# Output-projection weights prepared in the mLSTM blocks instead of the input projection, softmax scaling on GpSimd, one vector add moved

**Trace summary.** How to read it: one execution, slowest core, us unless ns; L and a number is a source line. 1 busy time by engine, 2 the same in 40 slices (tenths; PEclk the granted TensorE clock), 3 DMA queues, 4 the chain that set the end, 5 groups by cost and what they waited for, 6 DMA issues and landing times.

```text
span 1038.9 us, 13303 instructions
## 1 busy us (share of the span) xinstructions
PE 1018.2 (98%) x4933; PEld 842.0 (81%) x4933; DVE 725.7 (70%) x1153; ACT 499.7 (48%) x940; POOL 38.2 (4%) x64
## 2 busy tenths in 40 slices
PE   5999999999999999999999999999999999999997
PEld 4888888888888888878888888888888888888885
DVE  5352566661465567998777777777777788995796
ACT  7632545454453324665445454454454643444573
POOL 5020100000120000000000000000000000000000
PEclk9999999999999999999999999999999999999999
DMA  8126443430642224233232232231220999035104
GB/s 226 43 72 138 129 150 128 137 122 2 250 157 81 81 81 142 70 113 102 71 105 68 81 102 62 81 102 62 94 90 32 366 353 373 30 99 196 41 1 163
DMA packets 113249, 124.54 MB, mean 120 GB/s; under 512 B 13842, under 2 KB 81544, under 8 KB 113184
## 3 DMA queue, kind: packets, MB, share of 16 engines
q1 hardware_dynamic: 111648, 120.34, 36.0%
q0 software_dynamic: 1536, 3.34, 1.4%
HBM read 95.32 MB, written 28.34 MB: 119 GB/s over the span
## 4 chain that ended last, share of the span: by engine, by line
PE 95%; DVE 3%; ACT 1%; DMA 1%; issue 0%; SPq 0%; DVEq 0%
PE pz L1873 19%; PE pz L2170 7%; PE pz L2172 7%; PE pz L2171 7%; PE pd L2171 6%; PE pd L2172 6%; PE pd L2170 6%; PE pd L2191 4%; PE pd L2193 4%; PE pd L2194 4%; PE pz L2191 3%; PE pz L2193 3%; PE pz L2194 3%; PE pd L2099 3%; PE pd L2101 3%; PE pd L2100 3%
## 5 line engine op out<-in xcount | busy, mean ns | idle before, releaser
L1049 ACT ACTIVATE ws_hi<-raw 128x512 fp32r<-128x512 f32 x88 | 52.9, 626 | 103.5 <-PE pz L2172 48.0
L1873 PE MATMUL pz<-h_hi,w_hi 128*128 128x512 f32 x304 | 99.1, 399 | 3.0 <-DVE h_lo L1249 2.9
L1873 PE MATMUL pz<-h_lo,w_hi 128*128 128x512 f32 x304 | 96.7, 391 | 0.0
L1873 PE MATMUL pz<-h_hi,w_lo 128*128 128x512 f32 x304 | 96.3, 389 | 0.0
L2170 PE MATMUL pz<-ht_hi,ws_hi 128*128 128x512 f32 x240 | 93.7, 390 | 1.1 <-DVE u L1652 0.8
L2172 PE MATMUL pz<-ht_hi,ws_lo 128*128 128x512 f32 x240 | 93.4, 389 | 0.0
L2171 PE MATMUL pz<-ht_lo,ws_hi 128*128 128x512 f32 x240 | 93.4, 389 | 0.0
L2170 PE MATMUL pd<-ht_hi,ws_hi 128*128 128x512 f32 x200 | 77.8, 389 | 0.0
L2171 PE MATMUL pd<-ht_lo,ws_hi 128*128 128x512 f32 x200 | 77.8, 389 | 0.0
L2172 PE MATMUL pd<-ht_hi,ws_lo 128*128 128x512 f32 x200 | 77.8, 389 | 0.0
L1669 DVE SCALAR_TENSOR_TENSOR gate<-u,vec,gate 128x1023 f32<-128x1023 f32 (+1 forms) x44 | 56.5, 1284 | 19.4 <-ACT gate L1091 18.6
(11 more groups left out here) (298 smaller groups left out, 2452.1 us busy)
## 6 DMA issues: line engine op xcount, KB each, us to landing
raw<-in_w_up SPq DMA_DIRECT2D x48, 512.0 KB, 5.1
b<-in_w_down SPq DMA_DIRECT2D x49, 256.0 KB, 6.9
act_rows<-gate SPq DMA_DIRECT2D x22, 512.0 KB, 2.7
a<-act_rows SPq DMA_DIRECT2D x44, 256.0 KB, 4.6
raw<-in_w_in SPq DMA_DIRECT2D x14, 512.0 KB, 5.4
x_in<-in_x SPq DMA_DIRECT2D x8, 512.0 KB, 5.9
wo_hi_rows<-wo_new_hi SPq DMA_DIRECT2D x8, 512.0 KB, 2.6
wo_lo_rows<-wo_new_lo SPq DMA_DIRECT2D x8, 512.0 KB, 3.6
```

The lines of the kernel that those rows point to most:

```text
L1049: nc.scalar.activation(ws_hi[m][:, :, :], summand(p, i), ACT.Copy).then_inc(s["ws_hi_made"], 1)
L1873: ins = mm(dst[:, h * HALF:(h + 1) * HALF], w[:, c], v[:, h * HALF:(h + 1) * HALF], start=first, stop=last)
```

**Starting point.**

- median of 3 runs: 1041.29 us (1040.58 to 1041.36)
- profiled execution: 1040.58 us, span 1038.9 us
- granted TensorE clock, mean: 0.998
- PE / DVE / ACT / POOL busy: 1018.2 (98%) / 725.7 (70%) / 499.7 (48%) / 38.2 us (4%)
- DMA: 124.54 MB, read 95.32, written 28.34

**Reference program.**

```python
h = rmsnorm(x, norm1_g)
z = h @ w_in + b_in                       # 1024 x 2312
att = window_sink_attention(aq, ak, av, sinks)      # chunks of 64, window 128, 8 heads
ml = sigmoid(mo) * mlstm_chunkwise(silu(conv(mq, mk)), mv, mi, mf)
x = x + concat(rmsnorm(att, g_att), rmsnorm(ml, g_ml)) @ w_out
h = rmsnorm(x, norm2_g)
u = causal_dwconv(h @ w_up, w_conv, b_conv)         # w_up 1024 x 5632
gate, up = split(u)
x = x + (silu(gate) * up) @ w_down
out = rmsnorm(x, final_g)

# in window_sink_attention
lse = logaddexp(logsumexp(scores), sink)
probs = exp(scores - lse)
out = einsum(probs, v_band)
```

**Modification.** It has three parts. (1) The tiles of `w_out` are no longer split in blocks 7 to 14, stored and reloaded. They are loaded into `raw`, the two staging buffers of the input projection, and split one to an mLSTM block: `wo_high(i)` on ScalarE after `ml_gate_keep(i)` (the last after `mix_high(0)`), `wo_low(i)` on VectorE between `ml_out(i)` and `ml_carry(i + 1)`. They are written straight to their place. (2) The division by the softmax sum is done on the probabilities, by GpSimd, ahead of their transposition, instead of on the attention output, by VectorE. (3) The first `add_22` of the up-projection, `add_22(0)`, moves from before the loop over tiles to its place in the first iteration, behind the sums and splits of tile 1. The semaphore that tells of a cleared buffer at the start is split in two.

```diff
-WO_BLOCK = 7
@@ sync
-            def load_wo(k): ...
-            def store_wo(k): ...
-                if 0 <= b - WO_BLOCK - 3 < NK:
-                    store_wo(b - WO_BLOCK - 3)
-                if 0 <= b - WO_BLOCK - 1 < NK:
-                    load_wo(b - WO_BLOCK - 1)
-
-            sp.wait_ge(s["z_done"], ZT + 1)
-            for u in range(2):
-                sp.wait_ge(wo_stored[u], 32 * (NK // 2))
             for k in range(NK):
-                for dst, src in ((wo_hi, wo_hi_d), (wo_lo, wo_lo_d)):
-                    sp.dma_start(dst[:, k, :].bitcast(F32), src[k * P:(k + 1) * P, :]).then_inc(wo_loaded[0], 16)
-
+                if k < 2:
+                    sp.wait_ge(s["z_split"], ZT + k)
+                else:
+                    sp.wait_ge(s["wo_split"], k - 1)
...
+                    sp.dma_start(raw[:, (k + 1) % 2, :], w_out_d[r:r + P, :]).then_inc(wo_loaded[(k + 1) % 2], 16)
...
-            sp.wait_ge(s["z_split"], ZT + 1)
+            sp.wait_ge(s["wo_split"], NK)
             load_gate(0)
             load_gate(1)
@@ gpsimd
+            for n in range(NC):
+                _, kw = keys(n)
+                pool.wait_ge(s["att_summed"], 3 * n + 3)
+                p = probs[:, n % 2, :, 0:kw]
+                nc.gpsimd.tensor_tensor(p, p, inv[:, n % 2, :].unsqueeze(2).to_broadcast([P, 4, kw]), ALU.mult)\
+                    .then_inc(s["att_scaled"], 1)
@@ scalar
             def wo_high(k):
-                nc.scalar.activation(wo_new_hi[u][:, :], wo_raw[u][:, :], ACT.Copy, scale=gain)\
+                nc.scalar.activation(wo_hi[:, k, :], raw[:, (k + 1) % 2, :], ACT.Copy, scale=gain)\
                     .then_inc(s["wo_hi_made"], 1)
...
-                if 0 <= b - WO_BLOCK < NK:
-                    wo_high(b - WO_BLOCK)
...
                 if i < NT - 1:
+                    wo_high(i)
                     if i >= 1:
                         ml_square(i - 1)
                         ml_root(i - 1)
...
             mix_high(0)
+            wo_high(NK - 1)
@@ vector
             def att_sum(n):
...
-                if n >= 4:
-                    dve.wait_ge(s["att_kept"], n - 3)
-                nc.vector.reciprocal(inv[:, n % 4, :], total1[:, u, :]).then_inc(s["att_summed"], 2)
+                if n >= 2:
+                    dve.wait_ge(s["att_scaled"], n - 1)
+                nc.vector.reciprocal(inv[:, u, :], total1[:, u, :]).then_inc(s["att_summed"], 2)
             def att_keep(n):
-                dve.wait_ge(s["att_summed"], 3 * n + 3)
-                nc.vector.tensor_tensor(zq[:, n, :, :], bank[7][:, 0:256].rearrange("p (j d) -> p j d", j=4),
-                                        inv[:, n % 4, :].unsqueeze(2).to_broadcast([P, 4, HD]), ALU.mult)\
+                nc.vector.tensor_copy(zq[:, n, :, :],
+                                      bank[7][:, 0:256].rearrange("p (j d) -> p j d", j=4))\
                     .then_inc(s["att_kept"], 1)
...
-                    if half == 1 and 0 <= b - WO_BLOCK < NK:
-                        wo_low(b - WO_BLOCK)
...
                 ml_out(i)
+                wo_low(i)
                 if i + 2 < NT:
                     ml_carry(i + 1)
...
             turned_low(3, 4)
             sum_low(0, 3)
-            add_22(0)
 
             for i in range(FT):
...
-                if i:
-                    add_22(i)
+                add_22(i)
                 if i + 1 < FT:
                     sum_low(i + 1, 4)
@@ tensor
             def turn_probs(n):
-                pe.wait_ge(s["att_exped"], n + 1)
+                pe.wait_ge(s["att_scaled"], n + 1)
...
             def out_project(i, beside):
-                if i == 0:
-                    pe.wait_ge(wo_loaded[0], WO_COUNT[NK - 2] + 32 * NK)
...
+                        if n == 0:
+                            pe.wait_ge(s["wo_split"], k + 1)
```

More of the change, by code:

```diff
@@ L141 @@
 for _k in range(NK):
-    _loads[_k % 2] += 32 if _k < 4 else 16
-    WO_COUNT[_k] = _loads[_k % 2]
-WO_BLOCK = 7
+    _loads[(_k + 1) % 2] += 32 if _k < 4 else 16
+    WO_COUNT[_k] = _loads[(_k + 1) % 2]
 def hymba_kernel(nc, x, norm1_g, w_in, b_in, w_qk_conv, b_qk_conv, attn_sinks, g_att_out, g_ml_out,
@@ L171, in hymba_kernel @@
     x1_d = nc.dram_tensor("x1_rows", (S, D), F32, kind="Internal").ap()
-    wo_hi_d = nc.dram_tensor("wo_hi_rows", (D, D), F32, kind="Internal").ap()
-    wo_lo_d = nc.dram_tensor("wo_lo_rows", (D, D), F32, kind="Internal").ap()
     act_d = nc.dram_tensor("act_rows", (F, S), F32, kind="Internal").ap()
@@ L194, in hymba_kernel @@
         wo_lo = at(8, "wo_lo", [NK, D], F32R)
-        wo_raw = [at(30 + 2 * u, f"wo_raw{u}", [D]) for u in range(2)]
-        wo_new_lo = [at(30 + 2 * u, f"wo_new_lo{u}", [D], F32R) for u in range(2)]
-        wo_new_hi = [at(31 + 2 * u, f"wo_new_hi{u}", [D], F32R) for u in range(2)]
         z = at(16, "z", [ZT, S])
@@ L313, in hymba_kernel @@
         total1 = sb("total1", [P, 2, 4])
-        inv = sb("inv", [P, 4, 4])
+        inv = sb("inv", [P, 2, 4])
         den = sb("den", [P, 2, 4])
@@ L341, in hymba_kernel @@
             x_squared x_rooted x_rstd x_scaled x_turned h_hi_made h_lo_made
-            gate_w_spread z_hi_made z_split z_done z_evac
+            gate_w_cleared gate_w_spread z_hi_made z_split z_done z_evac
             gi_ready f_abs f_exp f_ln row_step inter_made floor_made rows_stored rows_spread
@@ L346, in hymba_kernel @@
             wo_hi_made wo_split
-            att_scored att_topped att_exped att_summed att_v_turned att_v_made
+            att_scored att_topped att_exped att_summed att_scaled att_v_turned att_v_made
             att_p_turned att_p_made att_done att_kept att_squared dve_step
@@ L363, in hymba_kernel @@
         wo_loaded = [sem(f"wo_loaded{i}") for i in range(2)]
-        wo_stored = [sem(f"wo_stored{i}") for i in range(2)]
         x1_stored = [sem(f"x1_stored{i}") for i in range(NT // 2)]
@@ L449, in _ @@
             load_x(range(NT // 2))
[L452 to L472, removed]
             for b in range(1, ZT + 1):
@@ L487, in _ @@
                     load_x(range(NT // 2, NT))
-                if 0 <= b - WO_BLOCK - 3 < NK:
-                    store_wo(b - WO_BLOCK - 3)
-                if 0 <= b - WO_BLOCK - 1 < NK:
-                    load_wo(b - WO_BLOCK - 1)
-            sp.wait_ge(s["z_done"], ZT + 1)
-            for u in range(2):
-                sp.wait_ge(wo_stored[u], 32 * (NK // 2))
-            for k in range(NK):
-                for dst, src in ((wo_hi, wo_hi_d), (wo_lo, wo_lo_d)):
-                    sp.dma_start(dst[:, k, :].bitcast(F32), src[k * P:(k + 1) * P, :]).then_inc(wo_loaded[0], 16)
+            for k in range(NK):
+                if k < 2:
+                    sp.wait_ge(s["z_split"], ZT + k)
+                else:
+                    sp.wait_ge(s["wo_split"], k - 1)
+                if k < 4:
+                    kv, a = k // 2, k % 2
+                    for pp in range(2):
+                        r = (kv * 4 + 2 * pp + a) * HD
+                        sp.dma_start(raw[pp * HD:(pp + 1) * HD, (k + 1) % 2, :], w_out_d[r:r + HD, :])\
+                          .then_inc(wo_loaded[(k + 1) % 2], 16)
+                else:
+                    r = 512 + (k - 4) * P
+                    sp.dma_start(raw[:, (k + 1) % 2, :], w_out_d[r:r + P, :]).then_inc(wo_loaded[(k + 1) % 2], 16)
             def up_tile(c):
@@ L673, in _ @@
                                     base=0, pattern=[[-1, P]], channel_multiplier=1).then_inc(s["const_made"], 1)
-            nc.gpsimd.memset(raw[:, 0, :], 0.0).then_inc(s["mem_made"], 1)
+            nc.gpsimd.memset(raw[:, 0, :], 0.0).then_inc(s["gate_w_cleared"], 1)
             nc.gpsimd.memset(fold[:, :], 0.0).then_inc(s["mem_made"], 1)
@@ L707, in _ @@
             pool.dma_start(sinks[:, :], attn_sinks[0, :].partition_broadcast(P)).then_inc(s["small_loaded"], 16)
-            pool.wait_ge(s["mem_made"], 8)
+            pool.wait_ge(s["mem_made"], 7)
             nc.gpsimd.memset(reset[:, 0:S:P], 0.0).then_inc(s["const_made"], 1)
@@ L809, in z_keep @@
                     act.wait_ge(s["row_step"], ROW_NEGMAX)
-                    for u in range(2):
-                        act.wait_ge(wo_stored[u], 32 * (NK // 2))
                 if j < AK:
@@ L880, in wo_high @@
             def wo_high(k):
-                u = k % 2
-                act.wait_ge(wo_loaded[u], WO_COUNT[k])
+                act.wait_ge(wo_loaded[(k + 1) % 2], WO_COUNT[k])
                 gain = column("g_att", k) if k < 4 else column("g_ml", k - 4)
-                nc.scalar.activation(wo_new_hi[u][:, :], wo_raw[u][:, :], ACT.Copy, scale=gain)\
+                nc.scalar.activation(wo_hi[:, k, :], raw[:, (k + 1) % 2, :], ACT.Copy, scale=gain)\
                     .then_inc(s["wo_hi_made"], 1)
@@ L1231, in spread_gates @@
                 dve.wait_ge(s["gate_w_loaded"], 16)
-                dve.wait_ge(s["mem_made"], 4)
+                dve.wait_ge(s["gate_w_cleared"], 1)
```

(10 more changed lines are left out.)

**Estimate beforehand.** PE alone was to set the input projection's pace; in the mLSTM stage PE was full and VectorE's chain as long. 1041.3 + 9.7 (mLSTM splits) + 1.7 (moved add_22) gave about 1052.5 us, range 1048.5 to 1057.

**Effect.** The edit cost 0.58% of the run time.

| | before | after |
|---|---|---|
| median | 1041.29 us (1040.58 to 1041.54) | 1046.63 us (1046.47 to 1047.72) |
| ratio | | 1.0058, interval 1.0045 to 1.0072 |
| profiled execution, its span | 1040.58, 1038.9 us | 1046.44, 1044.7 us |

A forecast was written before the change was run, and what follows sets the result against it.

The forecast's parts named there:

- The direction: Whole kernel: slower than before, chance 0.94; same 0.03, faster 0.03.
- the two places of the loss: mLSTM stage, 9.7 us for the w_out splits; up-projection, net 1.7 us for the first add_22.
- The relief in the input projection: Input projection: PE alone sets the pace, so removing eight splits and the DRAM round trip gains nothing.
- The scaling on GpSimd is free: Input projection: GpSimd scaling has two half blocks, about 15 us, to finish in and should cost nothing.
- The splits cost 9.7 us in the mLSTM stage: mLSTM stage: 6.4 us in blocks 1 to 5, 2.5 us in block 0, 0.8 us in block 6.
- a full 1.28 us on each of blocks 1 to 5: mLSTM blocks 1 to 5: a split between ml_t and the state lengthens each by 1.28 us, 6.4 us.
- this mechanism: mLSTM block 0: ScalarE's table load and a small root hold wo_high back, costing 2.5 us.
- block 6 at 0.8 us: mLSTM block 6: the split falls partly into a wait for mix_hi, costing 0.8 us; the last is hidden.
- the upper end of my range: mLSTM stage: idle PE time might lower the granted clock and add several us; range up to 1057 us.
- The moved add_22 costs 1.7 us: Up-projection: PE waits 2.5 us for the first add_22, 0.8 us given back next tile, net 1.7 us.
- The strongest case for the other side: VectorE slack absorbs the splits, lighter projection load shaves a little, ending at 1040.5 us; chance of faster 0.03.

**Why the prediction was wrong.**

The main cause of the 5.3 us is that the splits of w_out moved from a stage where nobody waited for VectorE and ScalarE into the mLSTM stage. There ScalarE is held up by a table load in block 0, and VectorE has next to no time to spare from block 4 on. With that part alone the kernel took 1045.35 us against 1041.29 us, 4.1 us more, and the mLSTM stage grew from 33.4 to 38.1 us. The direction was forecast and the two places of the loss too. The time, 1052.5 us with a range from 1048.5, was too high by 5.9 us.

**The relief in the input projection is worth nothing: right.** VectorE's busy time between 30 us and the end of that stage fell by 6.3 us (112.93 to 106.61) and ScalarE's by 7.1 us (107.74 to 100.60), yet TensorE did not wait for them before and worked the stage off in the same time after. The 17 MB less DMA traffic bought nothing either: no matmul had waited for the reload.

**The scaling on GpSimd is free: right.** It takes 1.99 us a chunk, and two kernels that differ in it alone took 1045.35 and 1045.47 us.

**The splits cost 9.7 us in the mLSTM stage: wrong, 4.4 us.** The step that failed is the one that laid a full 1.28 us on each of blocks 1 to 5, 6.4 us in all, because "there is next to no slack". These five blocks grew by 0.25, 0, 0.22, 0.97 and 0.96 us, 2.4 us in all (the last as measured where the granted clock stayed at 1.00 through that block). I had taken VectorE's order ml_t, state, ml_p for one that ends in the next sum on TensorE. It does not: the ml_p written behind `ml_out(i)` is that of the block after next, and the sum of block i + 1 uses the one written a round earlier. The rows that I rested on spoke against it: ml_p ended at 282.42 (281.67 and 0.75), and the sum had started at 282.15. So the sum does not stand behind that end, and VectorE had idle time in blocks 0 to 4. The trace had it in plain sight, above those rows:

```profile
279.88 0.16 DVE L1486 SCALAR_TENSOR_TENSOR den<-pz,gates_t 128x4 f32<-128x4 f32 x1 [1.15 <-PE pz L2064]
```

VectorE sat idle 1.15 us before its first operation in blocks 1 to 4, and not at all before that of a later block. The split of a block fills the idle time ahead of the next block's first operation, so those of blocks 1 to 3 found 1.15 us for their 1.28 us. With the low splits cut to a sixteenth in blocks 1 to 3, the stage became only 0.7 us shorter, 0.5 us of it the clock's; by my reasoning it would have been 3.6 us. The 4.4 us are made up so:

- 1.2 us in block 0. ScalarE's table load (1.28 us) and the small root stand ahead of the first high half, and VectorE waits 1.09 us for it. With that high half put ahead of the table load, on top of the kernel with the moved add put back, TensorE's third state product came 1.25 us sooner and the kernel took 1043.26 us instead of 1045.47 us, 0.5 us of it because the granted clock stayed up at the end of the stage. I had this mechanism, but sized it at 2.5 us, since I added the split itself to the wait. The Trainium skill, page "ScalarE activation tables: per-element evaluation and per-set limits", section "What a function is on this engine", gives 1283 ns between two functions in different sets; the trace agrees, with 1.28 us.
- About 0.5 us in blocks 1 to 3. With the splits of these blocks cut, 0.2 us of it went away, in block 3. The 0.25 us in block 1 stayed with its low split cut, and what causes it is not shown.
- About 2.2 us from block 4 on: 0.97 and 0.96 us in blocks 4 and 5, and 0.3 us behind them. The norm scaling of the first two row tiles and the first mix_low share VectorE's queue there, and behind the splits of blocks 4 and 5 no idle time is left to fill. In block 4 the split adds 1.19 us from its start to the next one, and the two scalings of zq took 0.80 us where they had taken 1.02 us, which leaves the 0.97 us. With the low splits cut in blocks 4 to 6, the stage was 2.2 us shorter, some 1.7 us of it beyond the clock. I had block 6 at 0.8 us and nothing behind it.
- 0.5 us of low clock. TensorE waits 1.8 us for VectorE, and then the granted clock is 0.50, the lower level of 1.2 GHz, for some 3 us. In that stretch a group of four small transposes takes 0.85 us, from its start to the next one's, instead of 0.44 us. My forecast had no term for the clock; the upper end of my range left room for it. Most of this hides behind VectorE: with twelve idle transposes in the wait the clock stayed at 1.00 and the stage was 0.54 us shorter.

The Trainium skill, page "TensorE: Matmul & The Clock Gate", section "Part 1: The HAM clock gate", has the array fall back to its lower level when it has been idle and says that the monitor's timing runs free of the kernel. The traces agree that it can fall after a wait. The wait alone did not decide it here: the same 1.8 us wait had the low clock behind it in three profiled executions and full clock in two.

**The moved add_22 costs 1.7 us: too high, 1.0 us.** TensorE lost 2.9 us at the product that needs it, more than the 2.5 us forecast, in part because that product had started at 434.17 before and not at the 434.4 of my forecast. But 1.8 us came back in place of 0.8 us. I counted only the longest of the waits in that tile: the kernel before had a second one, of 0.2 us, and small gaps between its products. Over the 60 matmuls in question the kernel before took 15.50 us and the changed one 13.69 us. Putting the add back alone brought 1046.63 to 1045.47 us. The price is not fixed: in two profiled kernels, those with low splits cut, the granted clock fell after this same wait, where TensorE is the limit, and the stretch took another 1.6 and 2.8 us.

The strongest case for the other side, that the splits would be absorbed, was half true: they are absorbed, but for 0.2 us, in blocks 1 to 3 and not around them. Left open is the share, in the time behind block 5, between VectorE's queue and ScalarE's, whose high half now also stands ahead of mix_hi; no kernel changed ScalarE alone there.

**What to carry to other kernels.**

Before you lay the cost of a new operation on a loop's period, find the idle time of its engine in that loop; the row where the engine waits shows it, and only what exceeds it is paid. Then follow each result to the round that uses it, since with operands made a round ahead the queue's order is not the chain. Look at the first and last rounds on their own: here a table load and the work of the next stage sit there, and 3.4 of the 4.4 us were paid in block 0 and from block 4 on.

**What was not expected of the hardware.**

A wait of 1.8 to 2.8 us on TensorE can be followed by a granted clock of 0.50, and what that costs depends on who is the limit: about 0.5 us behind a full VectorE, up to 2.8 us in a stretch that TensorE sets. So taking work away (splits 4 to 6) shortened its own stage by 2.2 us and the median by only 1.3 us, with the low clock behind a later wait in the profiled execution. And the first transposes, in the same code, reached full pace up to 2.8 us apart from execution to execution (11.4 to 14.3 us), and the last evacuation of the input projection began between 267.8 and 269.1 us.
